# Recurrent layer with the second 128 tokens in reversed order, and the second block with the convolution ahead of the keys

**Trace summary.** One profiled execution on the slowest core, in us unless ns is written; L12 is line 12 of the kernel. 1 busy time (PEld: TensorE's weight loads), 2 busy tenths in 40 slices (PEclk: granted clock), 3 DMA queues, 4 the chain that ended last, 5 costly groups with the idle time before them and its releaser, 6 DMA issues.

```text
span 869.3 us, 13540 instructions
## 1 busy us (share of the span) xinstructions
PE 842.5 (97%) x5555; PEld 734.1 (84%) x5555; DVE 600.8 (69%) x834; ACT 430.1 (49%) x662; POOL 52.7 (6%) x72
## 2 busy tenths in 40 slices
PE   9999999999999999999999999997898999999996
PEld 7988988869989999999988779984465999999995
DVE  7754547556698688688685765897766855665564
ACT  7555434446436646645636534634654644444432
POOL 8200004410000000000000000000000000000000
PEclk9999999999999999999999999999999999999999
DMA  8979865764543443345346776545446455555531
GB/s 286 322 228 269 237 213 213 274 220 150 157 131 107 135 146 118 126 146 178 113 146 211 261 260 241 197 146 178 161 170 218 134 175 180 191 194 188 176 121 49
DMA packets 102632, 160.10 MB, mean 184 GB/s; under 512 B 11317, under 2 KB 67993, under 8 KB 100266
## 3 DMA queue, kind: packets, MB, share of 16 engines
q1 hardware_dynamic: 102570, 159.24, 55.4%
HBM read 156.02 MB, written 3.21 MB: 183 GB/s over the span
## 4 chain that ended last, share of the span: by engine, by line
PE 81%; DVE 11%; ACT 3%; POOL 2%; issue 2%; DVEq 1%; POOLq 0%; ACTq 0%
PE acc L442 12%; PE acc L444 12%; PE acc L443 12%; PE acc L471 8%; PE acc L473 8%; PE acc L472 8%; PE misc L1167 4%; PE misc L2133 2%; PE misc L2135 2%; PE misc L2134 2%; DVE AT L1189 2%; DVE w_lo L415 2%; PE misc L854 2%; DVEq L1188 1%; PE misc L982 1%
## 5 line engine op out<-in xcount | busy, mean ns | idle before, releaser
L415 DVE TENSOR_TENSOR w_lo<-raw,w_hi 128x2048 fp32r<-128x2048 f32 x114 | 262.5, 2315 | 121.4 <-ACT w_hi L408 121.2
L408 ACT ACTIVATE w_hi<-raw 128x2048 fp32r<-128x2048 f32 x114 | 217.4, 1910 | 101.4 <-PE misc L2135 28.0
L442 PE MATMUL acc<-XH,w_hi 128*128 128x256 f32 x848 | 242.1, 286 | 1.1 <-DVE XL L597 1.1
L443 PE MATMUL acc<-XL,w_hi 128*128 128x256 f32 x848 | 240.3, 283 | 0.0
L444 PE MATMUL acc<-XH,w_lo 128*128 128x256 f32 x848 | 240.3, 283 | 0.0
L442 PEld LDWEIGHTS acc<-XH,w_hi 128*128 128x128 f32 x848 | 163.1, 192 | 3.8 <-issue 3.0
L443 PEld LDWEIGHTS acc<-XL,w_hi 128*128 128x128 f32 x848 | 163.1, 192 | 0.8
L444 PEld LDWEIGHTS acc<-XH,w_lo 128*128 128x128 f32 x848 | 163.0, 192 | 0.0
L471 PE MATMUL acc<-w_hi,XH 128*128 128x512 f32 (+1 forms) x224 | 87.4, 390 | 0.0
L473 PE MATMUL acc<-w_hi,XL 128*128 128x512 f32 (+1 forms) x224 | 85.7, 383 | 0.0
L472 PE MATMUL acc<-w_lo,XH 128*128 128x512 f32 (+1 forms) x224 | 85.5, 382 | 0.0
(11 more groups left out here) (284 smaller groups left out, 1282.9 us busy)
## 6 DMA issues: line engine op xcount, KB each, us to landing
raw<-in_hgrn_w_in_dram SPq DMA_DIRECT2D x32, 1024.0 KB, 5.5
ada_raw<-in_ada_w_dram SPq DMA_DIRECT2D x24, 1024.0 KB, 7.2
raw<-in_ffn_w_up_dram SPq DMA_DIRECT2D x22, 1024.0 KB, 5.0
raw<-in_pool_w_in_dram SPq DMA_DIRECT2D x15, 1024.0 KB, 6.0
raw<-in_ffn_w_down_dram SPq DMA_DIRECT2D x11, 1024.0 KB, 5.0
raw<-in_w_in_dram SPq DMA_DIRECT2D x10, 1024.0 KB, 5.4
raw<-in_pool_w_out_dram SPq DMA_DIRECT2D x8, 1024.0 KB, 5.1
raw<-in_hgrn_w_out_dram SPq DMA_DIRECT2D x8, 1024.0 KB, 5.1
```

Source lines behind the costliest of these rows:

```text
L408: self.hi_done.up(act.activation(self.w_hi[v % RING][:, 0:w], self.raw[j][:, 0:w], ACT.Copy), v)
L415: self.lo_done.up(dve.tensor_tensor(self.w_lo[j][:, 0:w], self.raw[j][:, 0:w], self.w_hi[v % RING][:, 0:w].bitcast(F32), ALU.subtract), v)
L442: pe.matmul(o, wh[:, k, c:c + P], xh[:, k, :], start=k == 0, stop=False)
L443: pe.matmul(o, wh[:, k, c:c + P], xl[:, k, :], start=False, stop=False)
```

**Starting point.**

- time, median of 3 runs: 872.05 us (871.6 to 872.45)
- profiled execution: 870.56 us, its span 869.3 us
- TensorE busy: 842.5 us, 97% of the span
- VectorE busy: 600.8 us, 69%
- ScalarE busy: 430.1 us, 49%
- TensorE's part of the chain of waits: 81%

**Reference program.**

```python
def hgrn2_mixer(h, w_in, lb, norm_g, w_out):             # recurrent layer, 16 heads of 128
    q, fz, i, gate = jnp.split(h @ w_in, 4, axis=-1)
    log_f = jnp.logaddexp(jnp.log(lb), jnp.log1p(-lb) + jax.nn.log_sigmoid(fz))
    k = (1.0 - lb) * jax.nn.sigmoid(-fz)
    # o_t = S_t^T q_t with S_t = diag(f_t) S_{t-1} + k_t v_t^T
    o = o * lax.rsqrt(jnp.mean(o * o, axis=-1, keepdims=True) + EPS)
    return (o * norm_g * jax.nn.silu(gate)) @ w_out

def _conformer_conv(a, gate, w, b, ng, nb):
    h = a * jax.nn.sigmoid(gate)
    h = _dwconv(h, w, b)                                  # 31 taps
    h = _group_layernorm(h, ng, nb, CV_GROUPS)
    return jax.nn.silu(h)

def second_block(...):                                    # one layer
    z = h @ w_in                                          # q, k, v, gate u/v, conv a/gate
    att = _neighbourhood_attention(q, k, v, kc, vc, rpb, rows)
    y = jnp.concatenate([att, sg, cv], axis=-1) @ w_out
    x = x + mod_l[2] * y
    x = x + mod_l[5] * _conv_ffn(h2, w_up, conv_w, conv_b, w_down)
    return _rmsnorm(x, final_norm_g)
```

**Patch.** In the recurrent layer the second 128 tokens are kept last token first. One buffer holds keys of one half and queries of the other, so that a level's scores of both halves come from one matmul of 128 columns instead of two of 64. VectorE no longer keeps the full running decay of both halves: small buffers of block decays (DB) hold the products of blocks, and level 7 has its own short update. VectorE places five levels instead of six, without a drain between them; ScalarE places levels 5, 6 and 7, in seven copies per head instead of two, and writes one more buffer per head. The gate uses the Silu function, and VectorE's multiplication for it is gone. In the second block the convolution is projected ahead of the keys, all its taps and its normalization stand among the projections, the first attention scores stand ahead of the last query tile, and the output projection begins with slices 4 to 7.

```diff
-        self.u_k = slab(8, *by_column(w_in2, 512))
+        self.u_k = slab(4, *by_column(w_in2, 512))
         self.u_cv = slab(4, *by_column(w_in2, 2048))
+        self.u_kx = slab(4)
+        self.slab[self.u_kx] = self.slab[self.u_k]
         self.u_sg = slab(4, *by_column(w_in2, 1536))
         self.u_v = slab(4, *by_k(w_in2, 1024))
...
+    def keys_of(self, t, h=None):
+        heads = [(TOK, 2)] if h is None else []
+        return view(t, (h or 0) * TOK, *heads, (2 * TOK + P, 2), (1, P))
+    def queries_of(self, t, h):
+        return view(t, (2 + h) * TOK, (P - 2 * TOK, 2), (1, P))
     def score_at(self, l):
             pe.wait_ge(self.V.h, self.V["xl", "out", 1, 1])
         for a in range(2):
             s = slice(t0 + a * P, t0 + a * P + P)
-            pe.matmul(misc[0][:, a * P:a * P + P], QK[:, 0, s], QK[:, 1, s], start=True, stop=True)
+            pe.matmul(misc[0][:, a * P:a * P + P], QK[:, a, s], QK[:, 1 - a, s], start=True, stop=True)
         for l in range(7):
             B = 1 << l
             bank, c = self.score_at(l)
-            for a in range(2):
-                s = slice(t0 + a * P, t0 + a * P + P)
-                rhs = view(KQ, (2 * l + 1) * 2 * TOK + t0 + a * P + B, (2 * B, 64 // B), (1, B))
-                o = misc[bank][:, c + 64 * a:c + 64 * a + 64].rearrange("p (n b) -> p n b", b=B)
-                pe.matmul(o, QK[:, 0, s] if l == 0 else KQ[:, 2 * l, s], rhs, start=True, stop=True)
+            keys = view(KQ, l * WIDE + P + t0, (1, P))
+            queries = view(KQ, l * WIDE + t0 + B, (TOK - B, 2), (2 * B, 64 // B), (1, B))
+            o = misc[bank][:, c:c + P].rearrange("p (a n b) -> p a n b", a=2, b=B)
+            pe.matmul(o, keys, queries, start=True, stop=True)
         bank, c = self.score_at(7)
-        self.T.up(pe.matmul(misc[bank][:, c:c + P], KQ[:, 14, t0:t0 + P], KQ[:, 15, t0 + P:t0 + TOK],
-                            start=True, stop=True), "scored", p, h)
+        keys, queries = (view(KQ, 7 * WIDE + t0 + n * P, (1, P)) for n in range(2))
+        self.T.up(pe.matmul(misc[bank][:, c:c + P], keys, queries, start=True, stop=True), "scored", p, h)
...
             dve.wait_ge(self.G.h, self.G["cleared"])
         md = view(self.mask_diag, 0, (0, 2), (1, P))
         n = V.up(dve.copy_predicated(AT[:, 0:3:2, :], md, misc[0][:, 0:2 * P].rearrange("p (n t) -> p n t", n=2)))
-        for l in range(6):
+        for l in range(5):
             B = 1 << l
             bank, c = self.score_at(l)
-            o = view(AT, B, (2 * P, 2), (2 * B, 64 // B), (1, B))
-            m = view(self.mask_level, l * 64, (0, 2), (B, 64 // B), (1, B))
+            o = view(AT, B, (2 * P - B, 2), (2 * B, 64 // B), (1, B))
+            m = self.mask_level[:, l, :].rearrange("p (n m b) -> p n m b", n=2, b=B)
             d = misc[bank][:, c:c + P].rearrange("p (n m b) -> p n m b", n=2, b=B)
-            dve.drain()
+            dve.wait_ge(V.h, n)
             n = V.up(dve.copy_predicated(o, m, d), "scores", p, h)
     def act_scores_of(self, p, h):
-        act, AT, (bank, c) = self.nc.scalar, self.AT[h], self.score_at(6)
+        act, AT = self.nc.scalar, self.AT[h]
         act.wait_ge(self.V.h, self.V["scores", p, h])
-        act.activation(AT[0:64, 0:3:2, 64:P], self.misc[bank][0:64, c:c + P].rearrange("p (n t) -> p n t", n=2), ACT.Copy)
-        self.A.up(act.activation(AT[:, 1, :], self.misc[bank][:, c + P:c + 2 * P], ACT.Copy), "exact", p, h)
+        for l in (5, 6):
+            B, (bank, c) = 1 << l, self.score_at(l)
+            for n in range(64 // B):
+                even, odd = 2 * B * n, 2 * B * n + B
+                for a, key, query in ((0, even, odd), (1, odd, even)):
+                    at = c + a * 64 + n * B
+                    act.activation(AT[key:key + B, 2 * a, query:query + B], self.misc[bank][key:key + B, at:at + B], ACT.Copy)
+        bank, c = self.score_at(7)
+        self.A.up(act.activation(AT[:, 1, :], self.misc[bank][:, c:c + P], ACT.Copy), "exact", p, h)
...
-        dve.wait_ge(V.h, V["gates", p // 2])
+        for half in range(2):
+            self.wait_freed(dve, self.u_wide[p // 2 * 2 + 1], half)
         dve.wait_ge(self.A.h, self.A["head_square", p])
...
-                                 self.SG[:, half, (2 * r + h) * P:(2 * r + h) * P + P], self.ident[:, :])
+                turn = view(self.ident, P - 1, (-1, P)) if half else self.ident[:, :]
+                m = pe.matmul(bank[:, h * TOK + half * P:h * TOK + half * P + P],
+                              self.SG[:, half, (2 * r + h) * P:(2 * r + h) * P + P], turn, start=True, stop=True)
...
+    def level_dims(self, l, block, row, token):
+        dims = [(block, TOK >> l), (row, 2), (token, 1 << l)]
+        return dims if l else [dims[1], dims[0]]
...
     def levels(self, p):
...
-        for l in range(LEVELS):
+        for l in range(7):
             B = 1 << l
-            dims = [(2 * B, TOK // B), (2 * TOK + B, 2), (1, B)]
-            src, dec, o = view(QK, 0, *dims), view(DD, 0, *dims), view(self.KQ, l * 4 * TOK, *dims)
-            if l == 0:
-                query = [(2, TOK)]
-                src, dec, o = (view(t, at + 2 * TOK + 1, *query) for t, at in ((QK, 0), (DD, 0), (self.KQ, 0)))
-                t = V.up(dve.tensor_tensor(o, src, dec, ALU.mult), "levels", p)
+            dims = self.level_dims(l, 2 * B, 2 * TOK + B, 1)
+            src, dec = view(QK, 0, *dims), view(DD, 0, *dims)
+            o = view(self.KQ, l * WIDE + P, *self.level_dims(l, 2 * B, B - P, 1))
+            if l:
                 dve.wait_ge(V.h, t)
-                src, dec = view(QK, 0, *dims), view(DD, 0, *dims)
-            else:
-                dve.wait_ge(V.h, t)
-                V.up(dve.tensor_tensor(o, src, dec, ALU.mult), "levels", p)
-            if l < LEVELS - 1:
-                other = view(DD, 2 * TOK + 2 * B - 1, (2 * B, TOK // B), (-B, 2), (0, B))
-                t = V.up(dve.tensor_tensor(dec, dec, other, ALU.mult))
+            n = V.up(dve.tensor_tensor(o, src, dec, ALU.mult), "levels", p)
+            if l < 6:
+                blocks = (view(self.DB[l], n, (2, TOK // B)) for n in range(2))
+                V.up(dve.tensor_tensor(self.DB[l + 1][:, :], *blocks, ALU.mult))
+                t = V.up(dve.tensor_tensor(dec, dec, view(self.DB[l], 1, *self.level_dims(l, 2, -1, 0)), ALU.mult))
+        dve.wait_ge(V.h, n)
+        first = view(DD, 0, (2 * B, TOK // B), (1, B))
+        t = V.up(dve.tensor_tensor(first, first, view(self.DB[6], 1, (2, TOK // B), (0, B)), ALU.mult))
+        dve.wait_ge(V.h, t)
+        V.up(dve.tensor_tensor(self.KQ[:, 7 * WIDE:7 * WIDE + 2 * TOK], QK[:, 0, :], DD[:, 0, :], ALU.mult),
+             "levels", p)
...
-                act.activation(QK[:, 0, s], self.sigma[:, 0, :], ACT.Copy, scale=l1)
-                A.up(act.activation(self.DD[:, 1, s], self.sigma[:, 1, :], ACT.Identity, bias=l0, scale=l1),
-                     "factors", p, h)
+                keys, decay = (self.sigma[:, n, :].rearrange("p (a t) -> p a t", a=2) for n in range(2))
+                act.activation(self.keys_of(QK, h), keys, ACT.Copy, scale=l1)
+                act.activation(self.queries_of(self.DD, h), decay, ACT.Identity, bias=l0, scale=l1)
+                A.up(act.activation(self.DB[0][:, h * TOK:h * TOK + TOK], self.sigma[:, 1, :], ACT.Identity, bias=l0,
+                                    scale=l1), "factors", p, h)
...
-                    A.up(act.activation(self.SG[:, half, :], acc[b][:, :], ACT.Sigmoid, bias=0.0), "gate", p, half)
+                    gate = act.activation(self.SG[:, half, :], acc[b][:, :], ACT.Silu, bias=0.0)
+                    self.freed(wide, half, gate)
...
-        k, cv, sg, v, q = self.u_k, self.u_cv, self.u_sg, self.u_v, self.u_q
+        k, cv, kx, sg, v, q = self.u_k, self.u_cv, self.u_kx, self.u_sg, self.u_v, self.u_q
         for n in range(4):
             self.project(k, n, n * P, HC, KD)
-            if n == 3:
+            self.pe_ada(KD + n)
+            if n in (1, 2):
                 for c in range(2):
-                    self.pe_turn("in2", 0, c, self.XN2)
-            self.pe_ada(KD + n)
-        for c in range(2):
-            self.pe_turn("in2", 1, c, self.XN2)
+                    self.pe_turn("in2", n - 1, c, self.XN2)
         for n in range(4):
-            self.project(k, 4 + n, n * P, X, KD, self.both_ready("in2") if n == 0 else None)
+            self.project(cv, n, n * P, X, KD, self.both_ready("in2") if n == 0 else None)
         for n in range(4):
-            self.project(cv, n, n * P, X, KD)
...
-        self.project_tokens(v, (2, 3), self.slab[v], 0, 512, HC)
+        self.project_tokens(v, (2, 3), self.slab[v][:1], 0, 512, HC, K=KD)
+        self.pe_group_mean()
+        self.project_tokens(v, (2,), self.slab[v][1:], 0, 512, HC, K=KD)
+        self.pe_group_square()
+        self.project_tokens(v, (3,), self.slab[v][1:], 0, 512, HC, K=KD)
         pe.wait_ge(self.V.h, self.V["vg", 1])
```

(225 more changed lines are left out.)

31 lines of the change are left out of this document (10 added, 21 removed).

**Effect.** New time over old: 0.9742, so faster.

The changed kernel takes 849.46 us (848.3 to 850.3, 4 runs) against 871.83 us (871.46 to 872.45, 4 runs): ratio 0.9742, 95% interval 0.9725 to 0.9759, 22.4 us less. The forecast was 846 us in a range of 838 to 859 us.

The account below looks back on a forecast made before the run. TensorE was taken to bound the recurrent layer, busy 63.37 of 64.00 us in two head pairs. From 872 us, 20 us for that layer and 6 us for the second block came off: 846 us, range 838 to 859 us.

Parts of the forecast that it names:

- A pass of 128 columns costs what one of 64 costs: Recurrent layer's level scores: every pass takes 0.11 us, so 14 passes less for each of 16 heads save 24.6 us.
- A fifth of that lost to waits, 20 us left: Recurrent layer: ScalarE's seven copies per head instead of two lengthen the road from scores to values; 20 us of gain stay.
- TensorE's waits in the layer, 4.6 us in the sum: Recurrent layer: the fifth of the 24.6 us gain taken as lost to waits, leaving 20 us.
- A pair was to take about 29 instead of 32 us: Recurrent layer: time of one head pair once TensorE makes 14 passes less per head.
- VectorE keeps up: Recurrent layer: VectorE's work, 25.7 us a pair, stays about even, busy about nine tenths of a pair.
- Second block, 6 us: Behind attention: the change returns most of TensorE's 8.7 us idle in 54 us, counted as 6 us net.
- the chain behind attention: The convolution's split units, reciprocal and remainder hold the output projection between 634.97 and 646.2 us.
- The feared wait of the projections for the taps: Second block, in the slower case: the convolution's taps on VectorE hold the projections by 5 us.
- The way to the other side: VectorE's order and ScalarE's copies bound each of eight pairs, 1 us more instead of 3 less; 885 us; slower 0.04.

**Why the prediction was right, and which of its steps missed.**

The main cause of the 22.4 us is that TensorE, which was busy 97% of the span, makes the level scores of a head in seven matmuls of 128 columns instead of fourteen of 64. With the fourteen put back, and all else of the change kept, the kernel took 876.71 us instead of 849.46: the whole gain was gone. Of these 27.3 us the added passes are 24.0 us; most of the rest is, by an estimate, a lower granted clock behind two waits. The second block's part of the change alone took 6.5 us off (864.83 us). The forecast counted 20 us for the recurrent layer and 6 for the second block; alone they took 16.8 and 6.5 us off. It came near because the passes were priced rightly. What it took off for losses was too little, and the 6 us came out in part for other reasons than it gave.

**A pass of 128 columns costs what one of 64 costs: right.** It was read off the diagonal scores, 0.44 us for four passes, beside 3.07 us for 28. After the change 14 passes take 1.57 us, 0.11 us each. 1.50 us for each of 16 heads make 24.0 us, where 24.6 were counted. The Trainium skill, page "TensorE: Matmul & The Clock Gate", section "LDWEIGHTS (loading the stationary operand)", puts the load of the stationary operand, in ns, at its number of columns over 1.2; for 128 columns that makes 107 ns by my estimate. The trace's pace is near it, with 110 ns a pass for 64 and for 128 moving columns. Its records of single loads are about 190 ns long and overlap; that the load is what sets the pace was not tried by itself.

**A fifth of that lost to waits, 20 us left: the mis-sized term.** The recurrent part alone took 16.8 us off; in the traces of the whole change, the stretch from the first head's scores to the turning of the context tokens is 15.4 us shorter. Two things were taken back of the 24.0 us. The larger miss was not in the sum at all: with the second half's tokens reversed, the heads are turned by matmuls with an identity instead of transposes, and four of them take 0.89 instead of 0.435 us, 3.6 us over eight turns. Only the second half needs the reversed identity; turning the first half by transposes as before would save about 1.8 us, an estimate from these two prices that was not tried. The other was foreseen and put about 1 us too low: TensorE's waits in the layer, 4.6 us in the sum. In the stretch its idle time grew by 5.6 us, from 3.4 to 9.0 us. Three times it stood 2.2 us, 6.7 us in total, before it could overwrite the scores, because ScalarE copies a head's scores out only behind a table load of 1.28 us, two sigmoids and three factors of the next pair, and now needs seven copies (1.5 us) where it needed two and writes one buffer more. That this place in ScalarE's order was the cause was shown by moving the copies ahead of the sigmoids, with no instruction added or taken: the wait fell to 0.8 us and the kernel took 843.94 us instead of 849.46. How much of the wait the added copies and the added buffer make was not tried. A pair was to take about 29 instead of 32 us; it took 30.8, and 29.6 with the copies moved.

**VectorE keeps up: right.** It was forecast to do about as much as before; it works 50.4 us in two pairs where it worked 51.8 in the same round before. With the copies moved, two pairs take 59.1 us with the same 50.4 us of VectorE in them and TensorE busy 58.57 us, so VectorE was not the limit there either.

**Second block, 6 us: the size came out, the reason only in part.** Its part alone took 6.5 us off. Up to the gate mixing nothing was gained in the second block: the same work was 15.0 us earlier at its start and 14.3 us earlier at the mixing. At the last turn before the feed-forward part it was 20.8 us earlier, so the gain fell in attention and the output projection. The forecast put it down to the chain behind attention, in which VectorE's last split units (4.40 us), the reciprocal (3.27 us) and the scaling of the convolution hold the output projection, and expected most of TensorE's 8.7 us of idle time back. But TensorE had other work beside that chain. Its windows before, of the steps of attention and of the stretch with that chain, and two of its waits show that the idle time stood among the steps:

```profile
592.40:629.40 37.00, 29.14 (x173) 12.74 (x173) 27.81 (x66) 19.82 (x47) 0.00 (x0) 0.95 0.51 171
629.40:648.00 18.60, 17.90 (x105) 11.37 (x107) 12.75 (x15) 10.54 (x18) 0.00 (x0) 1.00 0.56 198
```

```profile
PE misc L1823 <- ACT EE L1886: 5.1, 2, 2.8
PE acc L2002 <- DVE MIXL L1984: 0.7, 1, 0.7
```

The output projection waited 0.7 us for the convolution. The longest wait, 2.8 us for ScalarE's exponentials, stood behind the convolution's normalization too, but inside attention: ScalarE's square of the convolution, which needed the first group sum, came ahead of these exponentials. In the changed kernel TensorE is idle 6.5 us in attention (575.0 to 613.6 us) and not at all in the 15.4 us behind it, so 2.0 of 8.6 us came back, not most.

From the mixing to the last turn TensorE's idle time fell from 12.5 to 9.9 us and its busy time from 79.7 to 75.8 us. Of the busy time, 1.9 us are the two group sums, which now run ahead of the mixing, and about 1.9 us are, by an estimate from the windows, the granted clock, 0.95 over the 37.0 us above and 1.00 in attention after the change. That 6 us came out is therefore luck in part; these shares are read from the traces, and no run separates them. The feared wait of the projections for the taps didn't come: with this part alone TensorE was busy 59.00 of 59.00 us there, and in the whole change it waited 0.8 us among them, for a split unit and not for the taps.

**The way to the other side**, the loop of a pair lengthened by ScalarE's copies to 885 us, was half right in its mechanism and wrong in its size: TensorE's waits for the copies were 6.7 us, not the 32 us between 24 us gained and 8 us lost, and it waited 0.6 us for VectorE's level products and not at all for the taps.

**What to carry to other kernels.**

Count TensorE's passes, not its columns, when matmuls are as small as these (64 and 128 columns cost the same here): two that share a shape can be put side by side in one, and the layout (here a reversed half) that makes them share the stationary operand is worth some work on the other engines. When the bounding engine gets faster, read which result it needs next and where that stands in the order of the engine that makes it; the work may be short and still stand behind something long. Price every instruction that a new layout changes in kind, such as a transpose that becomes a matmul. And before a chain of another engine's work is given a price, read how long the bounding engine was idle beside it: here a chain of 11 us behind attention cost TensorE 0.7 us.

**What the runs showed of the hardware.**

A turn by a matmul with an identity, plain or reversed, costs twice a transpose in float32: 0.89 us for four matmuls, each recorded twice, against 0.435 us for four transposes, each recorded once. The Trainium skill, page "TensorE: Matmul & The Clock Gate", section "Terms", calls the transpose mode four times faster for FP32; here it is two times, and the measurement decides.

The clock after a short wait differs between kernels that are close: with fourteen matmuls per head the granted clock was 0.50 (1.2 GHz) right after two of the three waits of 2.2 us for ScalarE's copies, for about 10 us each time, and a head's level scores took 5.87 instead of 3.07 us. In the changed kernel the profiled execution had the same three waits and a granted clock of 1.00 in the 7.5 to 8.1 us behind each of them. So a wait of 2.2 us on TensorE cost more than itself in the one kernel and not in the other; why is open.
